# Earlier adding fetches in the last combine, and a rotation without TensorE

**Profile.** The page is one execution under the profiler, slowest core; times in us unless marked ns, Lnnn a source line. Parts: engine busy times, 40 slices in busy tenths (PEclk is TensorE's granted clock), DMA queues, the critical chain, the costliest instruction groups (busy, mean ns, idle before and its releaser), DMA issues.

```text
span 1596.6 us, 21615 instructions
## 1 busy us (share of the span) xinstructions
PE 1467.9 (92%) x8479; PEld 979.6 (61%) x8479; DVE 555.1 (35%) x1179; ACT 322.9 (20%) x753; POOL 217.4 (14%) x249
## 2 busy tenths in 40 slices
PE   8999999999988999989999989989999974989990
PEld 7888888875775333357888864448875762323330
DVE  1421244423363111133534336653515174111115
ACT  0111110222041111114100045430223032111112
POOL 0000000000002332222410000000000002343344
PEclk9999899999998999999999999989999995999995
DMA  8211331554566999876368698932435255889845
GB/s 308 77 53 57 132 105 57 207 192 159 203 260 237 356 391 397 330 318 227 110 225 332 235 338 306 369 148 87 183 109 208 106 211 196 354 348 394 330 138 167
DMA packets 86285, 357.74 MB, mean 224 GB/s; under 512 B 23081, under 2 KB 26697, under 8 KB 59681
## 3 DMA queue, kind: packets, MB, share of 16 engines
q1 hardware_dynamic: 51376, 274.41, 45.1%
q0 software_dynamic: 24512, 46.99, 8.8%
q10 hardware_dynamic: 10297, 34.97, 5.5%
HBM read 408.23 MB, written 33.11 MB: 276 GB/s over the span
## 4 chain that ended last, share of the span: by engine, by line
PE 79%; DMA 6%; DVE 6%; issue 3%; ACT 3%; SPq 1%; POOL 1%; ACTq 0%; POOLq 0%; DVEq 0%
PE PS L644 75%; DMA MKV<-in_moe_w_gu,OVR 2%; PE PS L1204 2%; DMA W<-in_fox_v 1%; DVE EX L1285 1%; PE PS L731 1%; DMA W<-in_mem_kt 1%; DMA O<-in_moe_w_down,OVR 1%; DMA W<-y_rows,SLOT 1%; SPq L515 1%; SPq L516 1%; PE PS L1226 1%; ACT X L1959 1%; PE PS L981 0%; POOL W L2433 0%
## 5 line engine op out<-in xcount | busy, mean ns | idle before, releaser
L644 PE MATMUL PS<-X,W 128*128 128x260 f32 x1264 | 290.7, 387 | 10.9 <-DMA W<-in_ab_w_in 6.7
L644 PEld LDWEIGHTS PS<-X,W 128*128 128x128 f32 x1264 | 240.3, 192 | 51.2 <-issue 10.2
L644 PE MATMUL PS<-O,W 128*128 128x260 f32 x1024 | 228.8, 383 | 2.4 <-DVE O L1667 1.6
L644 PEld LDWEIGHTS PS<-O,W 128*128 128x128 f32 x1024 | 193.7, 190 | 36.9 <-issue 3.4
L1897 ACT ACTIVATE BIG<-PS 128x512 f32<-128x512 f32 (+2 forms) x161 | 75.1, 468 | 307.0 <-PE PS L644 208.2
L644 PE MATMUL PS<-W,BIG 128*64 128x512 f32 x512 | 118.4, 616 | 2.0 <-DVE BIG L1800 2.0
L2374 POOL TENSOR_TENSOR SM<-SM,O 128x5 f32<-128x5 f32 x2 | 0.4, 196 | 806.2 <-DVE SM L1745 806.2
L1805 DVE SCALAR_TENSOR_TENSOR BIG<-BIG,SM,PS 128x256 f32<-128x256 f32 x32 | 15.4, 481 | 247.9 <-ACT BIG L2237 247.9
L644 PE MATMUL PS<-MKV,BIG 128*64 128x512 f32 (+1 forms) x384 | 91.4, 525 | 1.4 <-ACT BIG L1897 1.0
L644 PEld LDWEIGHTS PS<-W,BIG 128*64 128x64 f32 x512 | 37.2, 142 | 72.2 <-issue 72.2
L1278 DVE SCALAR_TENSOR_TENSOR X<-X,PS 128x260 f32<-128x260 f32 x64 | 27.1, 424 | 152.6 <-PE PS L644 152.6
(11 more groups left out here) (329 smaller groups left out, 1740.0 us busy)
## 6 DMA issues: line engine op xcount, KB each, us to landing
W<-in_moe_w_gu SPq DMA_DIRECT2D x64, 1024.0 KB, 10.7
TMP<-in_moe_w_down SPq DMA_DIRECT2D x32, 1024.0 KB, 9.7
W<-in_fox_kt SPq DMA_DIRECT2D x64, 512.0 KB, 5.6
W<-in_fox_v SPq DMA_DIRECT2D x64, 512.0 KB, 6.6
W<-in_mem_kt SPq DMA_DIRECT2D x16, 1024.0 KB, 9.0
W<-in_cache_mem_v SPq DMA_DIRECT2D x16, 1024.0 KB, 8.7
y_rows<-BIG ACTq DMA_DIRECT2D x32, 512.0 KB, 8.7
W<-in_mem_wkv SPq DMA_DIRECT2D x13, 1024.0 KB, 4.9
```

The costliest lines, as they stand in the source:

```text
L644: return nc.tensor.matmul(out, lhsT, rhs, start=start, stop=stop, **kw)
```

**Old kernel.**

| | before |
|---|---|
| median of 3 runs (lowest, highest) | 1591.64 us (1589.5, 1600.02) |
| the profiled execution: time, span | 1598.31 us, 1596.6 us |
| mean granted TensorE clock, share of full speed | 0.959 |
| busy: TensorE, VectorE, ScalarE, GpSimd | 92%, 35%, 20%, 14% |
| chain of waits, whole span: TensorE, DMA, VectorE | 79%, 6%, 6% |
| chain of waits, first 100 us: matmuls (L644) | 92.7% |

**Computes.**

```python
def rotary(x, pos):
    ...
    x1, x2 = x[..., :half], x[..., half:]
    return jnp.concatenate([x1 * cos - x2 * sin, x1 * sin + x2 * cos], axis=-1)

def post_norm(x, y, g, b):
    return layer_norm(DEEPNORM_ALPHA * x + y, g, b)

def hier_moe(x, w_gc, b_gc, w_gf, b_gf, w_up, w_gate, w_down):
    ...
    gates = jnp.zeros((n, N_EXPERTS), jnp.float32).at[jnp.arange(n)[:, None], expert_id].add(w_sel)
    h = jax.nn.silu(jnp.einsum('nd,edh->neh', xt, w_gate)) * jnp.einsum('nd,edh->neh', xt, w_up)
    y = jnp.einsum('neh,ehd->nd', h * gates[:, :, None].astype(h.dtype), w_down)
```

**Patch.** The product with `rot` goes, with its matrix, its waits and its evacuation. VectorE multiplies by a signed sine in four pieces of 32 partitions, each read from the neighbouring 32 partitions. In the last combine, `SOON` goes from 13 rounds to 12; the five adding fetches of those rows are issued ahead of the last overflow down weights, once the stores of rounds 0 to 11 have landed, and the five plain fetches behind those weights. The plain rows of layer 1 go to slots 2, 3, 6 and 7 of `W`.

```diff
@@ -179,15 +179,11 @@
     put("meanH", np.full((P, P), 1.0 / P))
     put("causal", np.where(i[None, :] <= i[:, None], 0.0, MB))
     put("before", i[:, None] < i[None, :])
-    rot = np.zeros((P, P))
-    for o in range(P):
-        rot[o + 32 if o % 64 < 32 else o - 32, o] = -1.0 if o % 64 < 32 else 1.0
-    put("rot", rot)
     inv = f(10000.0) ** (-np.arange(32, dtype=f) / f(32))
     pos = np.concatenate([np.arange(SEQ), np.full(NS, 1024)]).astype(f)
     ang = inv[i % 32][:, None] * pos[None, :]
     put("cos", np.cos(ang.astype(f)))
-    put("sin", np.sin(ang.astype(f)))
+    put("sin", np.where(i % 64 < 32, f(1), f(-1))[:, None] * np.sin(ang.astype(f)))
     lg = np.log(1.0 - 2.0 ** (-5.0 - np.arange(4)))
     dist = i[None, :] - i[:, None]
     put("decay", np.concatenate([np.where(dist >= 0, np.exp(lg[h] * np.maximum(dist, 0)), 0) / 8 for h in range(4)], 1))
@@ -275,7 +271,7 @@
         IDX = sb("IDX", [P, NR], i32)
         SLOT = sb("SLOT", [P, 2 * NT], i32)
         SLOT_LATE = sb("SLOT_LATE", [P, 2 * NT], i32)
-        SOON = (NR - 3) * P
+        SOON = (NR - 4) * P
         PS = ctx.enter_context(nc.psum_tensor("PS", [P, 8 * 512], f32))
 
         def bank(i, n=1):
@@ -450,7 +446,7 @@
         def fetched(l, t, c):
             cols = slice(c * D, (c + 1) * D)
             if t < NCH:
-                return W[:, 4 + t, cols]
+                return W[:, (2, 3, 6, 7)[t] if l else 4 + t, cols]
             return W[0:NS, 1, cols] if l else OF[0:NS, cols]
 
         FOX_IN = PROJ.block0["fox_in"]
@@ -784,12 +780,6 @@
                     last = mm(bank(4)[:, g * NS:(g + 1) * NS], STATE_POOL[:, g * P:(g + 1) * P], cst("win", 120)[:, g * NS:(g + 1) * NS])
                 last.then_inc(S("win_acc"), 1)
 
-            def rotate(r):
-                wait_out(pe, "ab_in", r % 2, [4 + r // 2])
-                if r >= 2:
-                    pe.wait_ge(S("rope_used"), r - 1)
-                mm(bank(6 + r % 2)[:, 0:HALF], cst("rot"), HT_[:, r // 2, (r % 2) * HALF:(r % 2 + 1) * HALF]).then_inc(S("rope_acc"), 1)
-
             def mix_pool(g):
                 pe.wait_ge(S("pool_diff"), 1)
                 for u in (2 * g, 2 * g + 1):
@@ -812,9 +802,7 @@
 
             pe.wait_ge(S("ps_zero"), 1)
             proj("ab_in", X, lambda m, h, pos: pe.wait_ge(S("ld_x1"), 16) if pos == 1 else None,
-                 {7: windows, 10: lambda: rotate(0), 11: lambda: rotate(1), 12: lambda: rotate(2), 13: lambda: both(lambda: rotate(3), lambda: mix_pool(0)),
-                  14: lambda: both(lambda: rotate(4), lambda: mix_pool(1)), 15: lambda: both(lambda: rotate(5), lambda: mix_pool(2)),
-                  16: lambda: both(lambda: mix_pool(3)), 17: lambda: rotate(6), 18: lambda: rotate(7),
+                 {7: windows, 13: lambda: mix_pool(0), 14: lambda: mix_pool(1), 15: lambda: mix_pool(2), 16: lambda: mix_pool(3),
                   20: lambda: key_rows(0), 21: lambda: key_rows(1), 22: lambda: key_rows(2), 23: lambda: key_rows(3)}, until=24)
 
             beside(1)
@@ -1493,11 +1481,14 @@
             def rotate(r):
                 hc = slice((r % 2) * HALF, (r % 2 + 1) * HALF)
                 x = HT_[:, r // 2, hc]
-                dve.wait_ge(S("rope_acc"), r + 1)
                 wait_out(dve, "ab_in", r % 2, [4 + r // 2])
-                V.tensor_tensor(ROPE_T[:, r % 2, :], bank(6 + r % 2)[:, 0:HALF], cst("sin")[:, hc], ALU.mult).then_inc(S("rope_used"), 1)
+                if r >= 2:
+                    dve.wait_ge(S("rope_out"), r - 1)
+                for a in range(4):
+                    there = slice(32 * (a ^ 1), 32 * (a ^ 1) + 32)
+                    V.tensor_tensor(ROPE_T[32 * a:32 * a + 32, r % 2, :], x[there, :], cst("sin")[there, hc], ALU.mult).then_inc(S("rope_used"), 1)
+                dve.wait_ge(S("rope_used"), 4 * r + 4)
                 link(V.tensor_tensor(x, x, cst("cos")[:, hc], ALU.mult))
-                dve.wait_ge(S("rope_used"), r + 1)
                 V.tensor_tensor(x, x, ROPE_T[:, r % 2, :], ALU.add).then_inc(S("rope_out"), 1)
 
             def key_rows(c):
@@ -2405,6 +2396,14 @@
                                              in_offset=bass.IndirectOffsetOnAxis(ap=OVR[:, at:at + 1], axis=0),
                                              bounds_check=2 * NE * P - 1, oob_is_err=False).then_inc(S("over_dn"), 16)
 
+                def fetch(t, c, rows, end):
+                    w = P if t < NCH else NS
+                    add = l == 1 and c == 0
+                    G.indirect_dma_start(out=XT[0:w, t, :] if add else fetched(l, t, c), out_offset=None, in_=y_rows[l][0:end],
+                                         in_offset=bass.IndirectOffsetOnAxis(ap=rows[0:w, c * NT + t:c * NT + t + 1], axis=0),
+                                         **({"bounds_check": end - 1, "oob_is_err": False} if l == 1 else {}),
+                                         **({"compute_op": ALU.add} if add else {})).then_inc(S(f"yg{t}"), 16)
+
                 for i in range(2):
                     gather(i)
                 pool.wait_ge(*routed(l, "router_out", "overflow"))
@@ -2419,6 +2418,12 @@
                         overflow_gu(v + 1)
                     if i + 3 < NR:
                         gather(i + 3)
+                    if l == 1 and i == NR - 2:
+                        pool.wait_ge(S("x_scaled"), NT)
+                        for q in range(2):
+                            pool.wait_ge(S(f"st_y{q}"), 16 * (NR // 2 + 6))
+                        for t in ORDER:
+                            fetch(t, 0, SLOT, SOON)
                     v = ROUNDS[i - 1] - FIXED if i else -1
                     if 0 <= v < FIXED - 1:
                         pool.wait_ge(*dn_done(l, v + FIXED))
@@ -2427,21 +2432,10 @@
                         t = i - 2
                         w = P if t < NCH else NS
                         G.tensor_scalar(XT[0:w, t, :], XT[0:w, t, :], ALPHA, None, ALU.mult).then_inc(S("x_scaled"), 1)
-                def fetch(t, c, rows, end):
-                    w = P if t < NCH else NS
-                    add = l == 1 and c == 0
-                    G.indirect_dma_start(out=XT[0:w, t, :] if add else fetched(l, t, c), out_offset=None, in_=y_rows[l][0:end],
-                                         in_offset=bass.IndirectOffsetOnAxis(ap=rows[0:w, c * NT + t:c * NT + t + 1], axis=0),
-                                         **({"bounds_check": end - 1, "oob_is_err": False} if l == 1 else {}),
-                                         **({"compute_op": ALU.add} if add else {})).then_inc(S(f"yg{t}"), 16)
-
                 if l == 1:
-                    pool.wait_ge(S("x_scaled"), NT)
                     pool.wait_ge(*gu_done(1, FIXED - 1))
-                    pool.wait_ge(S("st_y0"), 16 * (NR // 2 + 7))
-                    pool.wait_ge(S("st_y1"), 16 * (NR // 2 + 6))
-                    for t, c in FETCHES:
-                        fetch(t, c, SLOT, SOON)
+                    for t in ORDER:
+                        fetch(t, 1, SLOT, SOON)
                 for q in range(2):
                     pool.wait_ge(S(f"st_y{q}"), 16 * (NR // 2) * (l + 1))
                 for t, c in FETCHES:
```

**Effect.** Run time went down by 0.69%.

With the change the kernel took 1582.58 us (median of 12 executions, 1575.57 to 1591.81), the kernel before 1593.11 us in 12 executions (1584.23 to 1602.21). The ratio is 0.9931, 95% interval 0.9905 to 0.9958: 11.0 us less, between 6.7 and 15.1. In a later series the same kernel gave 0.9941 (0.9915 to 0.9966), 9.4 us less.

What follows compares the result with a forecast made beforehand. TensorE was taken to limit the first projection, and the last store's landing to start the late fetches at the end. 1591.6 - 3 - 2 + 0.5 gave about 1587 us, range 1581.5 to 1592.

Steps and rivals of the forecast that it cites:

- the rotation: First projection: eight rotation products of 0.43 us leave TensorE, 3.4 us, counted as 3; VectorE's added steps fit under a group.
- the tail: Kernel end: the last store lands sooner with early fetches moved ahead of it; gain 0 to 4 us, likeliest 2.
- Both mechanisms: TensorE freed of rotation products in the first projection, 3 us; last store landing sooner at the end, 2 us.
- The allowance for a later wait: After the rotation: a later wait for a load may take a little back, so 3 us counted of 3.4.
- The price of 128 more late rows: Late fetches at the end: one more round of fixed experts, up to 128 rows, costs perhaps 0.5 us.
- The strongest way to no gain: Tail: store's 9.2 us is its own latency; later adding fetches start VectorE 3 us later; ends about 1592 us.

**Why the prediction was right, and where its sizes were off.**

The forecast was 1587 us, as 3 us from the rotation, 2 us from the tail and 0.5 us back. The kernel took 1582.58 us, beside 1593.11 us for before. Both mechanisms hold; the sum came to 4.5 us and the traces show 7.0, because two terms were sized too small, and the measured 11.0 us (6.7 to 15.1) hold a part that the prediction did not speak of. With 7.0 us the kernel would have taken about 1586 us; that the measured median still lay in the range of 1581.5 to 1592 us, 1.1 us from its end, is luck, since the other 3.5 us were no part of its sum.

**Main cause.** Two pieces of the path to the end went, 3.5 us each. The first is TensorE's time for the eight rotation products in the first projection: between two evacuations around it 64.02 us became 60.51, in the whole change and with the rotation alone. The second is the time until the last store of expert rows has landed: with early fetches moving beside it the first late fetch starts 9.2 us after its issue, without them 5.15 us, and 0.5 us of that is given back behind it.

**The rotation, said to be 3.4 us with 3 counted.** Measured 3.51. The allowance for a later wait that would take some back was not needed: with the rotation alone, the execution stayed as far ahead of before from 88 us up to 478 us, at the same clock. A rotation was said to take VectorE about 2.3 us, from a step of 0.33 us, and took 2.73. A step of 32 partitions costs 0.45 us (1.81 for four, from 51.16 to 52.97): the four follow each other without overlap, though none needs another's result, while the sine step of 128 partitions before, which the cosine step behind it did not need, cost 0.33 (51.33 to 51.66). What keeps the four from overlapping was not tried. A rotation was still shorter than the 3.5 us of a group, so this cost nothing. The Trainium skill says, in the page "Vector Engine (DVE) Microarchitecture Reference", section "3.8 The reshape front-end and per-opcode configuration", that a 32-partition operation may write to any quadrant (block of 32 partitions) for free. The trace agrees for the instruction itself, 0.42 us with the rows moved beside 0.43 us for a step of 128 partitions in place; it does not for the distance between steps.

**The tail, said to gain 0 to 4 us, likeliest 2.** This was the mis-sized term: 4.05 us at the store, at the top of its range. The step that failed was to leave open how much of the store's 9.2 us was its own. With no fetch beside it the store lands after 4.25 us, and that still holds the end of the store issued ahead of it; 0.9 us more pass until GpSimd issues. The rest went while early fetches held 78.1% of the DMA engines' time: the store's first packet came about 2.4 us later, and its packets, once moving, took about 1.6 us longer. Shown by elimination, too: with twelve rounds fetched at the old place the gap stayed at 9.85 us, with the layer norm's loads moved away it stayed at 9.15 us, and with the new order alone it fell to 5.14 us. The gain differs between executions: from the store's issue to the end, the four traces with the new order have 36.0 to 37.3 us, and the kernel before and the one with the rotation alone 39.5 and 39.6, so that 2.2 to 3.6 us remain of it. The Trainium skill's page "DMA: Bandwidth & Descriptors", section "Queues, rings and completion order", says that each DMA engine takes turns between the queues it has work for, a packet at a time. The trace agrees in part: while the store moved, packets of three queues moved beside each other, but not in equal numbers (144 of the store, 220 of the fetches, 45 of the loads). Why none of the store's moved in the 1.75 us before that stays open.

**The price of 128 more late rows, said to be 0.5 us.** Measured 30.33 to 30.85 us from the first late fetch to the end, 0.5 us. The other traces lie near: 31.0 to 31.3 us with twelve early rounds, at the old place too, and 29.8 and 30.3 us with thirteen.

**The strongest way to no gain** was that the store's time is its own latency, and that VectorE starts 3 us later behind more late rows. The first fell: the store took 4.25 us. Of the second, little came: VectorE's first tile started 4.05 us behind the first late fetch (5.34 before), its second 8.8 us (7.7 before).

**What the prediction left out.** Executions of one kernel differ by 16 us and more with the granted clock, more than the change is worth. Compared at equal mean clock, by a line of 1.4 us per 0.001, the change brought 6.9 us (+-1.5) and, in a later series, 4.5 us (+-1.8). The clocks of the 12 executions of before that stand beside the first result are not known, so 29 others stand in for them; at equal clock these lie 1.4 us (+-1.2) above the 23 of the later series, and the two figures may differ in part for that. Both are a little low, because the mean is taken over the tail as well, in which TensorE stands and the clock is near 1.2 GHz (0.53): 3.5 us less of it raise the mean by about 3.5 x 0.46 / 1590 = 0.0010, to which the line ascribes 1.4 us that the change made. With these, 8.3 and 5.9 us stand on the two sides of the traces' 7.0. What remains of the plain 11.0 and 9.4 us goes, for some 2 us, with a mean clock that was higher by a further 0.0014 to 0.0016. Whether that is chance or belongs to the change stays open: the kernels without the rotation products showed mean clocks of 0.9659, 0.9662 and 0.9653, those with them 0.9627 to 0.9650, but thirty-two products put back onto TensorE lowered it by 0.0019 only, within its interval and far from four times as much.

**What to carry to other kernels.**

When the end of a kernel hangs on one last store, look at what the other DMA queues hold while it moves. Transfers issued shortly before it, even ones that nobody waits for at that moment, can double its time (8.3 us to landing here, 4.25 without them), and issuing them one idle gap earlier cost only the 0.5 us of the rows that it left for later. Small work between the matmul groups of a TensorE that never waits cost its full time (eight products 3.5 us); an engine that is 35% busy took it at several times the instructions. Read such gains as the distance between two instructions around the place in the trace, since a whole span may differ by twice as much with the granted clock alone.

**What the runs showed that was not expected.**

- The granted clock fell in the midst of full work, and not in every execution alike. In the profiled execution of before, TensorE had been busy 142.65 of the first 150 us at 1.00, was busy all of the next 30, and got 0.77 there; after, the same stage got 0.93. The mean over a span ranged from 0.958 to 0.969 in 29 executions of before, and 0.001 of it was worth 1.4 us.
- The store did not only move more slowly beside the fetches, it also began later: about 3.6 us after its issue, with 1.75 us in which no packet of its queue moved. In the four traces with fetches beside it, its first packet came 3.5 to 3.7 us after the issue, in the four without them 1.2 to 1.5 us.
- With the layer norm's loads moved earlier, the kernel was 2.3 us faster at equal clock (+-1.5) while the gap at the store stayed; the profile shows 0.6 us of it. The rest was not traced.
